# Even mixer attention: dividing a pair's output by its softmax sums, in place of the probabilities

**Profiler page.** The page is one execution under the profiler, slowest core; times in us unless marked ns, Lnnn a source line. Parts: engine busy times, 40 slices in busy tenths (PEclk is TensorE's granted clock), DMA queues, the critical chain, the costliest instruction groups (busy, mean ns, idle before and its releaser), DMA issues. The chain is left out here.

```text
span 3318.4 us, 50677 instructions
## 1 busy us (share of the span) xinstructions
PE 3205.3 (97%) x20394; PEld 2946.0 (89%) x20394; DVE 2250.6 (68%) x3840; ACT 1231.3 (37%) x2091; POOL 88.4 (3%) x189
## 2 busy tenths in 40 slices
PE   8999999988999999989999999989999999999999
PEld 7999999977889999989999999878888888877777
DVE  4979896478577777777777776665333656466654
ACT  4111112256553343364433343553222432334332
POOL 0000000001100000010000000000000000000000
PEclk9999999999999999999999999999999999999999
DMA  5545553200222222232222222112322320222232
GB/s 220 185 171 184 184 174 124 75 33 27 52 82 68 88 80 88 90 86 66 69 101 83 89 80 87 52 48 91 100 94 95 130 77 27 67 75 70 70 103 95
DMA packets 95288, 313.83 MB, mean 95 GB/s; under 512 B 11424, under 2 KB 15712, under 8 KB 93520
## 3 DMA queue, kind: packets, MB, share of 16 engines
q1 hardware_dynamic: 88128, 290.04, 25.4%
q0 software_dynamic: 6928, 20.55, 2.2%
HBM read 300.06 MB, written 4.19 MB: 92 GB/s over the span
## 5 line engine op out<-in xcount | busy, mean ns | idle before, releaser
L687 PE MATMUL psum<-zh,wh 128*128 128x512 f32 (+4 forms) x2352 | 759.2, 369 | 27.6 <-DVE sx L3784 9.4
L656 ACT ACTIVATE wh<-raw 128x512 fp32r<-128x512 f32 (+3 forms) x551 | 447.1, 817 | 842.8 <-PE psum L687 446.5
L687 PE MATMUL psum<-zh,rawl 128*128 128x512 f32 (+4 forms) x2352 | 737.4, 359 | 0.0
L687 PE MATMUL psum<-zl,wh 128*128 128x512 f32 (+4 forms) x2340 | 733.8, 359 | 0.0
L666 DVE TENSOR_TENSOR rawl<-raw,wh 128x512 fp32r<-128x512 f32 (+3 forms) x551 | 502.1, 926 | 242.6 <-ACT wh L656 241.2
L687 PEld LDWEIGHTS psum<-zh,wh 128*128 128x128 f32 x2352 | 432.3, 190 | 80.0 <-issue 33.7
L1165 PE MATMUL psum<-formq,wh 128*128 128x386 f32 x1848 | 479.0, 340 | 15.2 <-DVE formq L968 4.7
L687 PEld LDWEIGHTS psum<-zh,rawl 128*128 128x128 f32 x2352 | 434.7, 190 | 41.5
L687 PEld LDWEIGHTS psum<-zl,wh 128*128 128x128 f32 x2340 | 432.4, 190 | 40.4 <-issue 3.5
L1165 PEld LDWEIGHTS psum<-formq,wh 128*128 128x128 f32 x1848 | 336.7, 189 | 21.3 <-DVE rawl L666 6.7
L771 DVE SCALAR_TENSOR_TENSOR h<-psum,mod,h 128x512 f32<-128x512 f32 (+1 forms) x288 | 169.8, 627 | 187.8 <-PE psum L687 187.5
(11 more groups left out here) (497 smaller groups left out, 4589.6 us busy)
## 6 DMA issues: line engine op xcount, KB each, us to landing
raw<-in_wup SPq DMA_DIRECT2D x176, 512.0 KB, 4.0
modw<-in_mod_w SPq DMA_DIRECT2D x128, 512.0 KB, 3.5
raw<-in_w_sw SPq DMA_DIRECT2D x36, 512.0 KB, 3.5
raw<-in_wdn SPq DMA_DIRECT2D x64, 256.0 KB, 3.7
raw<-in_wdn SPq DMA_DIRECT2D x32, 448.0 KB, 3.3
adaw<-in_ada_w SPq DMA_DIRECT2D x8, 1024.0 KB, 16.2
raw<-in_wdn SPq DMA_DIRECT2D x16, 512.0 KB, 3.9
raw<-in_od_in SPq DMA_DIRECT2D x16, 512.0 KB, 3.5
```

The costliest lines, as they stand in the source:

```text
L656: nc.scalar.activation(hi_of(n, i), x, ACT.Copy).then_inc(w_hi, 1)
L687: last = nc.tensor.matmul(psum[:, at + to:at + to + e - s], w[:, q * P:(q + 1) * P], x[:, q, s:e], start=(q == 0 and j == 0), stop=(q == s ...
```

**Timings so far.**

| what | us |
|---|---|
| time, median of 3 | 3321.45 (3320.8 to 3321.55) |
| span of the profiled execution | 3318.4 |
| TensorE busy, whole span | 3205.3 (97%) |
| VectorE busy, whole span | 2250.6 (68%) |
| ScalarE busy, whole span | 1231.3 (37%) |
| first Exp of the even mixer's units to the last product with values | about 693 to 861 |

**Task.**

```python
s_loc = einsum(qb, kb) * scale;  s_loc = where(valid, s_loc, NEG)
s_ctx = einsum(qb, k_ctx) * scale
p = softmax(concatenate([s_loc, s_ctx, s_sink], -1), -1)
o = einsum(p[..., :nloc], vb) + einsum(p[..., nloc:nloc + lc], v_ctx)
```

**Change tried.** The probabilities are no longer multiplied by the inverse of their sums. Their transposes wait for the Exp alone. The inverses of a pair's two sums are made together, once a pair. After the pair's products with the values, two products of the spread inverses with the identity put, for each head, its 128 inverses into 64 partitions beside the output in PSUM. ScalarE copies the undivided output as before, and VectorE multiplies the copy by the inverses in place. On VectorE the maximum of a unit now comes first in every step.

```diff
             def transposes(i):
...
-                pe.wait_ge(at_p, i + 1)
+                pe.wait_ge(at_e, i + 1)
...
+                pe.wait_ge(at_p, i + 2)
+                for u in pair:
+                    last = nc.tensor.matmul(psum[u.r, E_INV:E_INV + P], rinv[:, u.k:u.k + 1].to_broadcast([P, 64]),
+                                            ident[:], start=True, stop=True)
                 last.then_inc(at_pv, 2)
...
-                    u = EUNITS[i - 3]
                     act.wait_ge(at_pv, i - 1)
-                    nc.scalar.activation(u.pair_out, psum[:, E_OUT:E_OUT + P], ACT.Copy).then_inc(at_o, 2)
+                    nc.scalar.activation(EUNITS[i - 3].pair_out, psum[:, E_OUT:E_OUT + P],
+                                         ACT.Copy).then_inc(ev_summed, 2)
...
-            def divide(i):
-                u = EUNITS[i]
-                r = slice(u.k, u.k + 1)
-                dve.wait_ge(at_sink, i + 1)
+            def inverse(i):
+
+                r = slice(EUNITS[i].k, EUNITS[i].k + 2)
+                dve.wait_ge(at_sink, i + 2)
                 link(dve, "dve", nc.vector.tensor_tensor(rsum[:, r], rsum[:, r], esink[:, r], ALU.add))
-                link(dve, "dve", nc.vector.reciprocal(rinv[:, r], rsum[:, r]))
-                nc.vector.tensor_scalar(u.probs(), u.probs(), rinv[:, r], None, ALU.mult).then_inc(at_p, 1)
+                nc.vector.reciprocal(rinv[:, r], rsum[:, r]).then_inc(at_p, 2)
+
+            def divided(i):
+                out = EUNITS[i].pair_out
+                dve.wait_ge(ev_summed, SUMMED + i + 2)
+                nc.vector.tensor_tensor(out, out, psum[:, E_INV:E_INV + P], ALU.mult).then_inc(at_o, 2)
 
             for i in range(NE + 2):
-                if SECOND_S <= i < NE:
+                if 1 <= i < NE:
                     maximum(i)
-                if 1 <= i <= NE:
-                    divide(i - 1)
-                if 1 <= i < SECOND_S:
-                    maximum(i)
+                if i >= 2 and i % 2 == 0 and i <= NE:
+                    inverse(i - 2)
...
                 beside_dve(dve, run, i, chunks_at(i - 1) if i else 0)
+                if i >= 3 and i % 2:
+                    divided(i - 3)
```

More of the change, by code:

```diff
@@ L1965, in build @@
         at_sink, zq_lo = S("att_sink"), S("ev_query_lo")
-        ek_hi, eq_hi, ek_lo = e_sq, e_sq, e_kn
+        ek_hi, eq_hi, ek_lo, ev_summed = e_sq, e_sq, e_kn, e_perm
         EK_HI, EQ_HI, EK_LO = 6, 9, 2
@@ L1969, in build @@
             ("vv_transposed", "vv_copied", "mix_sum", "mix_done", "ev_cat_hi", "ev_cat_lo")]
-        E_SUM, E_SPR, E_ROT, E_VT, E_S, E_PT, E_OUT, E_MIX = 3584, 2048, 3072, 2048, 1024, 2048, 3072, 3584
+        E_SUM, E_SPR, E_ROT, E_VT, E_S, E_PT, E_OUT, E_INV, E_MIX = 3584, 2048, 3072, 2048, 1024, 2048, 3072, 3328, 3584
+        SUMMED = 1
         KROW, VROW, QROW, VVROW, UROW = 0, 2, 3, 7, 11
```

**Effect.** New time over old: 1.004, so close to no change.

The changed kernel takes 3335.45 us (median of 4, 3333.86 to 3338.97) against 3321.5 us of the kernel before: 14.0 us more, ratio 1.004 with a 95% interval of 1.0028 to 1.0052. That is slower, and above the range given.

What follows compares the result with a forecast made beforehand. TensorE was taken to bound most of the even mixer's 48 units (693 to 861 us). Terms: -6 + 3.5 + 3 + 2 = +2.5 us, less about 2 us for earlier side work, close to nothing: 3322 us, range 3311 to 3333.

Steps and rivals of the forecast that it cites:

- The gain: Even mixer, 693 to 861 us: TensorE's division waits give back 4.5 us, clock 1.5, VectorE's earlier side work about 2.
- VectorE's side work that starts earlier: Where side work came first on VectorE, it now starts earlier: about 2 us less.
- the clock part: Longest division wait (2.9 us) stands ahead of TensorE's low clock and may take part of it along: 1.5 us gained.
- The two products of a pair: Added on a mostly full TensorE: about 0.08 us each by value products' spacing, 24 pairs, 3.5 us.
- In the first 32 units the maximum moves: VectorE's multiplication must follow ScalarE's output copy, ahead of the next maximum: 0.4 us on perhaps half of 15 pairs, 3 us.
- From unit 32 on an overlap is lost: Second part: next maximum ran before the output copy came; about 1 us on four many-key pairs, partly hidden: 2 us.
- this way to slower: Strongest way to slower: 24 pairs each lose 0.5 us or more before the next maximum, clock dip stays: 3332 us; slower 0.28.

**Why the prediction was wrong.**

The prediction was 3322 us in a range of 3311 to 3333, with a chance of 0.28 for slower; the kernel took 3335.45. Units are numbered 0 to 47, one head and one block of queries each; an even unit is the first of a pair. The main cause of the loss is VectorE's wait before the new multiplication of a pair's output: it needs ScalarE's copy of that output and stands, in program order, ahead of the next unit's maximum. VectorE waited 48.0 us there in 23 of the 24 pairs (to 876 us). With the multiplication moved behind the next maximum, and all else the same, the kernel took 3316.61 us where the kernel before took 3323.44 on the same chip; with an operation of the same size left in place but free of the wait, and the division left out, it took 3316.05. From 14.0 us slower to 6.8 us faster, the wait is worth about 20.8 us (13.95 + 6.83, each against the kernel before as measured beside it; 13 to 27 us at the ends of the two intervals). In the two profiled executions, whose spans differ by 17.5 us, 13.8 us of it is there at the start of the last Exp; the cause of the rest, which comes behind that, stays open.

The Trainium skill, page "PSUM — Partial Sum Buffer", section "Engine vs sequencer instructions", calls the queues of VectorE and ScalarE strictly first in, first out. The trace agrees: the scores of unit 40 were complete at 843.56 us, VectorE was idle for 3.15 us up to 846.52, and the maximum still came only at 847.66, behind the multiplication.

The steps of the prediction, one by one. What a unit loses is told by the start of its Exp, set against the kernel before and against the unit ahead of it.

- **The gain: 4.5 us of TensorE's waits for the division come back, 1.5 us more from the clock, and 2 us from VectorE's side work that starts earlier.** The waits did go: TensorE's 6.2 us of waiting for the division are gone from the trace of the changed kernel. With the stall removed the kernel is 6.8 us faster (ratio 0.997 to 0.9989, so 3.7 to 10.0 us), products included; without the products as well it is 7.7 us faster (3315.7 against 3323.44), near the 8 us that were counted on this side. That is in part luck, as no run shows the three parts one by one and the clock part isn't borne out: the faster kernel with the late multiplication shows the same granted clock, 0.66, from 815 to 830 us as the kernel before, and in the changed kernel the dip moved (0.89 there, 0.72 from 862 to 880 us). The profiled execution with the late multiplication took 3319.49 us, 2.9 above its median, so other executions of it may lack that dip.
- **The two products of a pair cost 0.08 us each, 3.5 us in all.** Mis-sized on TensorE: eight instructions of the value products are four products, as each product of 32-bit data shows as two (48 new products, 96 instructions), and 0.66 us is their busy time and not their spacing. From the start of the value products to the start of the transposes, with 16 instructions of value products, it was 1.02 us before (835.76 to 836.78 us) and is 1.24 us with the two products (843.50 to 844.74 us): 0.22 us a pair, 5.3 us in 24 pairs. The time felt less of it: leaving them out gained 0.9 us of median with the multiplication moved, which the intervals don't resolve.
- **In the first 32 units the maximum moves by 0.4 us, on half of 15 pairs: 3 us.** The size of one was right, the number of pairs wrong. The even units from 4 to 30 lose 11.1 us in the changed kernel and 4.7 with the multiplication moved; the difference is 6.4 us in 14 pairs, 0.45 each, and 12 of the 14 pay between 0.3 and 0.7 us. That fits the kernel's one place for scores there, by which a unit's scores wait for the Exp of the unit before; no run tested it apart.
- **From unit 32 on an overlap is lost, about 1 us a pair on the four pairs with many keys, partly hidden: 2 us.** This is the step that failed. The even units from 32 on lose 10.9 us, and 1.2 with the multiplication moved; the five from 38 on lose 10.1 and 0.3, or 2 us a pair, with few keys as well as many. The three at 32 to 36 lose no more than with the multiplication moved (0.8 and 0.9 us); they lie partly where the clock was 0.66 in that run and 0.89 in the changed kernel, so they can't be compared well. The estimate looked at one moment, the copy 1.3 us behind the start of a maximum. It left out what happens next: the late maximum makes the Exp late, and VectorE's step of the chunkwise mix, which stands behind the maximum, is what TensorE's part of the mix waits for (8.9 us in five waits, 0.6 before). So TensorE's next scores, values and transposes come late, and with them the next copy, for which VectorE waits again. Two copies of outputs that followed each other 6.1 us apart now do so in 8.25; with the multiplication moved it was 6.0. TensorE was busy 14.88 of 15 us from 830 to 845 before and 12.30 after.

The prediction named this way to slower itself: each of the 24 pairs waits for the copy before its next maximum and loses 0.5 us or more while the clock dip stays, at 3332 us. All 24 waited; the 22 with a maximum behind them lost 0.7 us each on average (6.4 and 9.7 us against the multiplication moved). The chance for slower was too low for the same reason as the sum: two estimates of the wait, read from single moments, were treated as its price, though in both moments, in the kernel before, the copy ended no earlier than the maximum started (743.25 and 743.24 us, then 832.55 and 830.94).

**What to carry to other kernels.**

When an operation moves to another engine's program, look first at what stands behind it there: an instruction that waits for the end of a long chain delays everything after it, and if one of those feeds the same chain again, the delay comes back in each round (here about 2 us in each of five pairs). Place it behind the work that feeds the others. Here one step later was enough to turn 14.0 us of loss into 6.8 us of gain with the same instructions.

**What the runs showed beside this.**

VectorE had 23.5 us less work and the kernel lost 14.0 us: TensorE had waited 6.2 us for the work that went, and VectorE's new wait of 48.0 us took more than that back. The dips of the granted clock differ between the profiled executions, one of each kernel. With an operation of the same size that waits for nothing, none shows between 800 and 880 us (1.00 in all stretches). With the multiplication behind the next maximum, TensorE was busy 2.36 of the 4 us from 814 to 818 at the full clock, and from 818 to 820 us 0.55 was granted. With the operation that waits for nothing it was busy 1.90 of the same 4 us, also at the full clock, and no dip followed. What decides between the two is not shown.
